# First stage of a hybrid decoder layer: copies of turned tiles in front of the next square, squares three tiles ahead, value gemms in front of the turn

### What is the reference?

```python
def rms_norm(x, g):
    xf = x.astype(jnp.float32)
    y = xf * lax.rsqrt(jnp.mean(xf * xf, axis=-1, keepdims=True) + NORM_EPS)
    return (y * g.astype(jnp.float32)).astype(x.dtype)

def decoder_layer(x, ple, pos, ret_state, kv_cache, lw, rel_bias):
    ...
    h = rms_norm(x, ln1)
    split_idx = [int(s) for s in np.cumsum(IN_SPLITS)[:-1]]
    rq, rk, rv, rg, aq, ak, av, gr, ga = jnp.split(h @ w_in_l, split_idx, axis=-1)
    ...
```

### Which lines change?

On ScalarE the order at tile t becomes: evict the value gemm, copy turned tile t+2, square tile t+3; the two first copies stand in front of the square of tile 2. On TensorE the value gemm of tile t stands in front of the turn of tile t+2.

```diff
@@ -846,11 +846,11 @@
         turn_x(0)
         turn_x(1)
         for it in FIRST:
+            pe_project(it)
             if it[0] == "v" and it[1] == 0:
                 t = it[2]
                 if t + 2 < 17:
                     turn_x(t + 2)
-            pe_project(it)
             if it == ("v", 0, 1):
                 tables()
         pe_scores(0)
@@ -1139,18 +1139,19 @@
             A.copy(out=gt1[:, 512 * i:512 * (i + 1)], in_=bank(bank_of["gt", i])).then_inc(*act_ev("gt", i))
         square(0)
         square(1)
+        turned(0)
+        turned(1)
         square(2)
-        turned(0)
-        square(3)
-        turned(1)
         for it in FIRST:
             if it[0] == "v" and it[1] == 0:
                 t = it[2]
+                act_project(it)
                 if t + 2 < 17:
                     turned(t + 2)
-                if t + 4 < 17:
-                    square(t + 4)
-            act_project(it)
+                if t + 3 < 17:
+                    square(t + 3)
+            else:
+                act_project(it)
             if it == ("v", 0, 1):
                 tables()
         act_probs(0)
```

### What does the profiler show before the change?

One profiled execution on the slowest core, in us unless ns is written; L12 is line 12 of the kernel. 1 busy time (PEld: TensorE's weight loads), 2 busy tenths in 40 slices (PEclk: granted clock), 3 DMA queues, 4 the chain that ended last, 5 costly groups with the idle time before them and its releaser, 6 DMA issues.

```text
span 1569.4 us, 26415 instructions; the slowest of 8 cores (1552.0 to 1569.4 us)
## 1 busy us (share of the span) xinstructions
PE 1440.7 (92%) x8887; PEld 772.7 (49%) x8887; DVE 832.5 (53%) x1549; ACT 581.9 (37%) x1273; POOL 283.2 (18%) x348
## 2 busy tenths in 40 slices
PE   5999988989559997998999997999999999999997
PEld 2445554556345543444555554554554554554443
DVE  2134436777544463554434444646556556656776
ACT  4554335555204544666222223530220220120664
POOL 2112204233261343444000001200000000000111
PEclk9999998999759998999999998999999999999999
DMA  9442242331382225111722015468999999971122
GB/s 222 119 102 88 91 92 53 66 67 39 80 135 77 64 62 104 31 31 29 175 41 55 1 29 147 97 119 134 152 175 157 176 161 153 167 138 53 55 81 81
DMA packets 60186, 152.91 MB, mean 97 GB/s; under 512 B 14164, under 2 KB 35801, under 8 KB 54936
## 3 DMA queue, kind: packets, MB, share of 16 engines
q0 software_dynamic: 8352, 43.52, 19.2%
q10 hardware_dynamic: 1540, 44.00, 14.4%
q1 hardware_dynamic: 50164, 63.71, 14.1%
HBM read 173.70 MB, written 65.01 MB: 152 GB/s over the span
## 4 chain that ended last, share of the span: by engine, by line
PE 79%; DMA 5%; DVE 5%; issue 4%; ACT 3%; SPq 2%; POOL 1%; DVEq 0%; ACTq 0%; POOLq 0%
PE psum L288 71%; DMA xt<-x 1%; PE psum L683 1%; SPq L1911 1%; DMA xr<-x 1%; DVE smq L1424 1%; DMA wscr<-ml 1%; ACT x2T L1267 1%; DVE sc L1354 1%; DMA lscr<-stT 1%; PE psum L631 1%; PE psum L652 1%; PE psum L810 1%; DMA ml<-lscr 1%; PE psum L717 1%
## 5 line engine op out<-in xcount | busy, mean ns | idle before, releaser
L288 PE MATMUL psum<-wm,rT 128*128 128x512 bf16 (+1 forms) x1088 | 240.7, 380 | 0.1
L288 PE MATMUL psum<-h2T,wm 128*128 128x411 bf16 (+1 forms) x1280 | 224.3, 337 | 1.1 <-ACT h2T L1223 1.1
L1603 DVE TENSOR_TENSOR xb<-psum,xb 128x512 f32<-128x512 f32 (+1 forms) x272 | 185.7, 689 | 44.9 <-DVE xb L1603 27.9
L1246 ACT ACTIVATE rl<-psum 128x411 f32<-128x411 f32 (+1 forms) x160 | 82.0, 513 | 317.5 <-PE psum L288 317.4
L288 PE MATMUL psum<-wr,hT 128*128 128x512 bf16 x768 | 187.1, 391 | 0.7 <-DVE rt L1669 0.7
L288 PEld LDWEIGHTS psum<-h2T,wm 128*128 128x128 bf16 x1280 | 123.9, 97 | 101.0 <-issue 3.7
L288 PEld LDWEIGHTS psum<-wm,rT 128*128 128x128 bf16 (+1 forms) x1088 | 104.6, 97 | 127.4 <-issue 5.5
L1612 DVE TENSOR_TENSOR rT<-psum,rl 128x411 bf16<-128x411 f32 (+1 forms) x160 | 93.7, 586 | 132.4 <-ACT rl L1246 132.4
L288 PE MATMUL psum<-hT,wqk 128*128 128x512 bf16 x640 | 154.2, 386 | 2.6 <-ACT q0T L1076 2.6
L288 PE MATMUL psum<-hT,t1w 128*128 128x411 bf16 (+1 forms) x640 | 119.2, 340 | 0.0
L288 PEld LDWEIGHTS psum<-wr,hT 128*128 128x128 bf16 x768 | 72.7, 101 | 80.4 <-issue 10.1
(11 more groups left out here) (212 smaller groups left out, 1942.1 us busy)
## 6 DMA issues: line engine op xcount, KB each, us to landing
ks<-ck ACTq DMA_DIRECT2D x16, 1023.5 KB, 39.1
vs<-cv ACTq DMA_DIRECT2D x16, 1023.5 KB, 32.4
wm<-w_up POOLq DMA_DIRECT2D x8, 1024.0 KB, 41.8
wm<-w_dn POOLq DMA_DIRECT2D x8, 1024.0 KB, 30.1
y<-xb SPq DMA_DIRECT2D x16, 512.0 KB, 2.7
kt<-rk SPq DMA_DIRECT2D x17, 432.0 KB, 3.4
xr<-x SPq DMA_DIRECT2D x14, 512.0 KB, 3.9
wr<-w_ret POOLq DMA_DIRECT2D x6, 1024.0 KB, 18.2
```

The costliest lines, as they stand in the source:

```text
L288: ins = T.matmul(out, lhsT=l, rhs=r, start=(i == 0), stop=(i == n - 1))
L1246: A.activation(out=rl[nu % 4][:, 0:w], in_=ps[:, nu % 4, 0:w], func=AF.Relu).then_inc(*act_up("rl", j, fi, bi))
L1603: V.tensor_tensor(out=xv, in0=ps[0:rows, bank_of["dn", j, t, hf], :], in1=xv, op=ALU.add).then_inc(*dve_dn("dadd", j, t, hf))
```

### How long did it take before?

| | |
|---|---|
| time, median of 3 | 1568.17 us (1564.68 to 1570.65) |
| profiled execution | 1570.41 us, span 1569.4 us (core 7) |
| busy over the span | TensorE 92%, VectorE 53%, ScalarE 37%, GpSimd 18% |
| 0 to 24 us: TensorE busy, granted clock | 6.49 us, 1.00 |
| 24 to 42 us | 14.45 us, 0.81 |
| 42 to 58 us | 16.00 us, 1.00 |
| 58 to 83 us | 23.96 us, 1.00 |
| 83 to 100 us | 15.94 us, 1.00 |
| 100 to 120 us | 18.44 us, 1.00 |

### What happened to the run time?

Slower: a run takes 2.2% more time than it did.

The changed kernel took 1602.67 us (median), the kernel before 1567.24 us beside it: a ratio of 1.0223, 95% interval 1.0197 to 1.0249, so about 35 us slower. All ratios here leave out executions in which the cores of one die ran at a lower clock and the time was some per cent longer (one of 1770.53 us here). The experiments ran on other chips, each beside the kernel before on the same chip, so kernels of different chips are compared by ratio.

What follows compares the result with a forecast made beforehand. It took the first 120 us to be paced by TensorE, fed by a loop through four engines; losses of 8.5 us in each of two middle groups, some 7 in the last and about +1 in the first gave 1593 us, 1580 to 1605 in 8 of 10 cases.

Steps and rivals of the forecast that it cites:

- The direction: Whole kernel: slower by over 0.5%, chance 0.91; within 0.5%, 0.06; faster by over 0.5%, 0.03.
- trip of 5.44 us through four engines: First 120 us: TensorE turn, ScalarE copy and square, GpSimd factor, VectorE scaling; about 3 us idle for each tile but every fourth.
- forecast loss of 8.5 us in a middle group of four tiles: First stage, each of two middle groups: about 18.5 us where it took about 10, so 8.5 us lost.
- its own terms: Time of a group of four tiles after the change: 1.7 + 0.4 + 3 x 5.4, given as about 18.5 us.
- the loop would take back what the earlier first copy gains: First group, held by the arrival of x: first gemms start earlier, then the loop takes that back; about +1 us.
- the prediction's other side: Later stages take up the stalls, first gemms keep some 5 us from the earlier copy: kernel ends at 1563 us.
- the granted clock: First stage: longer gaps may also lower TensorE's clock, which was 0.81 from 24 to 42 us; no size given.
- sum of 24 + 1 us: First stage: 8.5 us in each middle group and some 7 us in the last, about 24; first group about +1.
- the third and the last together (15.5 us): First stage: 8.5 us lost in the second middle group, some 7 us in the last, which has one turn fewer.
- the loss stays to the end: Later stages start when the first one ends, so its loss, about 24 us and about +1 us, stays.

### Why was the prediction right, and which terms were too small?

The direction and the mechanism were right. The prediction said that after the change the square behind the copy of a turned tile is that of the very next tile, so that a trip of 5.44 us through four engines lies between neighbouring turns, where before there was another turn in between. The trace after has 5.45 us between them, with waits of 3.1 us where one gemm fills the trip; before, one wait of 0.93 us stood in the same group.

The main cause is the distance of the squares, three tiles ahead in place of four, with each square behind a copy that waits for a turn. With squares four tiles ahead again, and all else as changed, the kernel took 1.0005 (0.9991 to 1.002) of the time before: the whole loss is gone. With the orders of the gemm, the copy and the eviction undone and the squares left three ahead, it took 1.0192, nearly the changed kernel's 1.0223. And with squares three ahead but each square put in front of the copy, so that it no longer waits for the turn, it took 1.0053.

The forecast loss of 8.5 us in a middle group of four tiles was right (its own terms add up to 18.3 us a group, which it took as 18.5): the group took 18.8 us in place of 10.1 us.

That the loop would take back what the earlier first copy gains at the start was right as well, but not its price of about 1 us. On the median core the first copy came 5.1 us earlier (14.5 in place of 19.6 us), yet the first group and the gemms behind it ended 4.7 us later (59.6 in place of 54.9 us). On the slowest core the turn of tile 5 waited 3.44 us, and of the loss there 1.7 us are the clock: the 32 matmuls behind that wait took 8.76 us, where 7.07 us are the full clock's. Even with squares four ahead the early copies brought nothing: first scores at 114.75 us, 115.25 us before, well short of the 5 us that the prediction's other side would have kept.

The other term that was too small is the clock. The prediction named it ("the longer gaps may also lower the granted clock") but put nothing for it into its sum of 24 + 1 us, and so came to 1593 us, 10 us under the measured time. In the changed kernel the granted clock was 0.85 from 42 to 142 us on the slowest core, and the gemms behind a group, which wait for nothing, took 15.5 us in place of 13.8 us. With a spare gemm in each wait the clock was 1.00 from 42 us on, the trips still took 5.4 us, and the first stage was 7.8 us shorter than the changed kernel's on the same chip (140.65 against 148.45 us). What is then left over the kernel before, 140.65 - 115.25 = 25.4 us, is near the predicted sum of 25 us, if the two chips are alike. That it is so near is in part luck: on the median cores the kernel with the spare gemms lost 3.3 us of it in the first group (1 us forecast), 8.4 us in the second (8.5 us), 13.8 us in the third and the last together (15.5 us). So of the 34 us lost in the first stage some 26 us are the trips and some 8 us the clock that the waits bring about. TensorE was busy 15.7 us longer, but a slow gemm inside a trip costs little: where it took 2.94 us in place of 1.89 us, the wait behind it was 2.06 us in place of 3.06 us. At the kernel's end only a part of the 8 us was seen: on one chip the means of the two kernels lay 3.7 us apart, 95% interval 0.9 to 6.5 us. Behind the first stage, the attention stage took 7.6 us longer in the kernel with the spare gemms (365.5 against 357.9 us), for a reason that stays open.

That the loss stays to the end was right: of the changed kernel's loss 34 us were there at the end of the first stage and 35 us at the end of the kernel.

### What carries over to other kernels?

When an engine works ahead in a loop through several engines, count how many steps of the loop lie between an operation and the one that waits for it: the time of the whole trip divided by that number is the pace, and one step less can turn a small wait into a stall on every tile. A short operation placed behind one that waits for the stalled engine inherits that wait, as the square did behind the copy. And where the granted clock falls with the idle stretches, price a stretch of TensorE's idle time twice: the stretch itself, and the slower matmuls behind it.

### What did the runs show of the hardware that was not expected?

In the changed kernel the granted clock fell with waits of TensorE of 3.11, 3.06 and 2.06 us in the second group of four tiles and a gemm and a turn between them: it was 0.91 over the group and 0.89 over the 15.5 us of unbroken work behind it, where the first 32 matmuls took 8.76 us in place of 7.07 us. With a spare gemm in each wait, which left 1.3 to 1.4 us of it, the clock stayed at 1.00. It also stayed at 1.00 over the same group and the gemms behind it with the square in front of the copy, where waits of 2.19 and 1.93 us fell on every second turn.
